# Moving the layer-norm gain and shift of x from VectorE to GpSimd in a two-layer encoder trunk

**Profiler page.** How to read it: one execution, slowest core, us unless ns; L and a number is a source line. 1 busy time by engine, 2 the same in 40 slices (tenths; PEclk the granted TensorE clock), 3 DMA queues, 4 the chain that set the end, 5 groups by cost and what they waited for, 6 DMA issues and landing times.

```text
span 1560.1 us, 17628 instructions
## 1 busy us (share of the span) xinstructions
PE 1396.9 (90%) x6912; PEld 1163.8 (75%) x6912; DVE 1052.4 (67%) x1355; ACT 630.8 (40%) x826; POOL 129.5 (8%) x230
## 2 busy tenths in 40 slices
PE   2899987989889787999979999898998987899996
PEld 2688865968678576888868888687876975688885
DVE  6677766667687647787566876567758766556545
ACT  0544423464543323444324444245544332254441
POOL 4001111001000001010010111100000000000000
PEclk7899998979999888999979999997999997799998
DMA  9587882565435333878737788446453432355652
GB/s 339 177 270 263 297 303 88 171 201 176 149 122 162 122 108 108 268 269 287 268 98 238 263 292 291 156 123 216 140 183 123 155 115 88 102 185 179 213 185 76
DMA packets 193188, 295.19 MB, mean 189 GB/s; under 512 B 13577, under 2 KB 157233, under 8 KB 193105
## 3 DMA queue, kind: packets, MB, share of 16 engines
q1 hardware_dynamic: 172336, 220.43, 43.0%
q0 software_dynamic: 20768, 73.63, 13.8%
HBM read 292.97 MB, written 1.05 MB: 188 GB/s over the span
## 4 chain that ended last, share of the span: by engine, by line
PE 72%; DVE 16%; issue 5%; ACT 3%; DMA 3%; POOL 1%; SPq 0%; DVEq 0%; ACTq 0%
PE pg L773 60%; DMA aw<-in_w_ada_dram 2%; DVE scr L1434 2%; DVE acc L1310 2%; DVE wlo L1279 1%; PE pt L1064 1%; PE pt L1076 1%; PE pt L798 1%; PE pt L1074 1%; PE pt L737 1%; ACT whi L487 1%; DVE acc L1230 1%; DVE stats L1387 1%; DVE x L1381 1%; DVE lnw L1378 1%
## 5 line engine op out<-in xcount | busy, mean ns | idle before, releaser
L1279 DVE TENSOR_TENSOR wlo<-wraw,whi 128x1024 fp32r<-128x1024 f32 (+1 forms) x408 | 487.2, 1202 | 375.3 <-ACT whi L487 374.1
L487 ACT ACTIVATE whi<-wraw 128x1024 fp32r<-128x1024 f32 (+1 forms) x408 | 422.8, 1040 | 524.6 <-PE pg L773 516.2
L773 PE MATMUL pg<-whi,hhi 128*128 128x512 f32 (+1 forms) x1120 | 461.7, 412 | 33.1 <-DVE hlo L1698 14.5
L773 PE MATMUL pg<-whi,hlo 128*128 128x512 f32 (+1 forms) x1120 | 446.1, 398 | 0.0
L773 PE MATMUL pg<-wlo,hhi 128*128 128x512 f32 (+1 forms) x1120 | 445.9, 398 | 0.0
L773 PEld LDWEIGHTS pg<-whi,hhi 128*128 128x128 f32 x1120 | 220.4, 197 | 83.6 <-issue 28.8
L773 PEld LDWEIGHTS pg<-whi,hlo 128*128 128x128 f32 x1120 | 220.2, 197 | 47.7
L773 PEld LDWEIGHTS pg<-wlo,hhi 128*128 128x128 f32 x1120 | 220.8, 197 | 44.6 <-issue 2.9
L1310 DVE SCALAR_TENSOR_TENSOR acc<-aw,sc,acc 128x1024 f32<-128x1024 f32 x128 | 163.9, 1281 | 25.1 <-DMA aw<-in_w_ada_dram 21.9
L773 PE MATMUL pg<-whi,athi 128*128 128x512 f32 x352 | 141.0, 400 | 6.6 <-DVE wlo L1279 5.8
L361 POOL DMA_DIRECT2D aw<-in_w_ada_dram x128 | 68.1, 532 | 882.8 <-DVE acc L1310 875.9
(11 more groups left out here) (305 smaller groups left out, 1227.8 us busy)
## 6 DMA issues: line engine op xcount, KB each, us to landing
wraw<-in_ffn_w_up_dram SPq DMA_DIRECT2D x176, 512.0 KB, 4.8
aw<-in_w_ada_dram POOLq DMA_DIRECT2D x128, 512.0 KB, 5.3
wraw<-in_w_in_dram SPq DMA_DIRECT2D x104, 512.0 KB, 4.8
wraw<-in_ffn_w_down_dram SPq DMA_DIRECT2D x88, 512.0 KB, 4.5
pro<-in_w_ada_dram SPq DMA_DIRECT2D x8, 1024.0 KB, 14.4
wraw<-in_w_branch_dram SPq DMA_DIRECT2D x16, 512.0 KB, 4.5
wraw<-in_w_o_dram SPq DMA_DIRECT2D x16, 512.0 KB, 3.9
lnbc<-in_ln_g_dram POOLq DMA_DIRECT2D x6, 512.0 KB, 5.8
```

The source lines that it names most:

```text
L487: act.activation(whi[:, n % 4, 0:size], wraw[:, q, o:o + size], ACT.Copy).then_inc(S["w_hi"], 1)
L773: ins = pe.matmul(out_ap, a[i], b[j], start=first and n == 0, stop=last and n == 2, skip_group_check=group)
L1279: dve.tensor_tensor(lo, a, whi[:, n % 4, 0:size].bitcast(F32), ALU.subtract).then_inc(S["w_lo"], 1)
```

**Starting point.**

| | before |
|---|---|
| time, median of 3 runs | 1561.88 us (1559.58 to 1563.69) |
| profiled execution: its own time | 1561.88 us |
| profiled execution: span | 1560.1 us |
| TensorE matmul busy | 1396.9 us (90%) |
| VectorE busy | 1052.4 us (67%) |
| ScalarE busy | 630.8 us (40%) |
| GpSimd busy | 129.5 us (8%) |
| chain that ended last | PE 72%, DVE 16%, issue 5%, ACT 3%, DMA 3%, POOL 1% |

**Task.**

```python
for l in range(DEPTH):
    mod = (sc @ w_ada[l] + b_ada[l]).reshape(B, N_SUBLAYERS, 3, D_MODEL)[:, :, :, None, :]
    m = mod[:, 0]
    y = _swiglu(_modulate(x, m), ffn_w_up[l, 0], ffn_w_down[l, 0])
    x = _layer_norm(DEEPNORM_ALPHA * x + 0.5 * (1.0 + m[:, 2]) * y, ln_g[l, 0], ln_b[l, 0])
    m = mod[:, 1]
    y = _mixer(_modulate(x, m), w_in[l], ...)
    x = _layer_norm(DEEPNORM_ALPHA * x + (1.0 + m[:, 2]) * y, ln_g[l, 1], ln_b[l, 1])
    m = mod[:, 2]
    y = _swiglu(_modulate(x, m), ffn_w_up[l, 1], ffn_w_down[l, 1])
    x = _layer_norm(DEEPNORM_ALPHA * x + 0.5 * (1.0 + m[:, 2]) * y, ln_g[l, 2], ln_b[l, 2])
```

**Change tried.** For stages 1 to 5 the four operations (gain and shift of two tiles) go from VectorE's program into GpSimd's, between the modulation loads: ahead of the stage's seventh load, and ahead of nothing in the last stage, which has no loads. The loads of the `lnbc` rows move to the same place, right behind the operations. The final gain and shift, after the last sub-layer, stay on VectorE.

```diff
--- before.py
+++ after.py
@@ -397,6 +397,15 @@
                         pool.wait_ge(S["ln_var"], at("ln_var", NT * s + t + 1))
                         pool.tensor_tensor(rstd[:, t:t + 1], var[:, t:t + 1], mhalf[:, 0:1], ALU.pow).then_inc(S["ln_rstd"], 1)
 
+                def affine(stage):
+
+                    for t in range(NT):
+                        pool.wait_ge(S["ln_xt"], NT * (stage + 1) + t + 1)
+                        pool.wait_ge(S["ln_rows"], 32 * (stage + 1))
+                        pool.tensor_tensor(x[:, t, :], x[:, t, :], lnbc[:, 0, :], ALU.mult).then_inc(S["x_gain"], 1)
+                        pool.wait_ge(S["x_gain"], NT * stage + t + 1)
+                        pool.tensor_tensor(x[:, t, :], x[:, t, :], lnbc[:, 1, :], ALU.add).then_inc(S["x_affine"], 1)
+
                 def stage_loads(s):
 
                     stage = 3 * l + s
@@ -405,12 +414,18 @@
                     if stage < STAGES - 1:
                         clear_columns(stage)
                     for g in range(first, done):
+                        if g == first + 6:
+                            if stage:
+                                affine(stage - 1)
+                                pool.wait_ge(S["x_affine"], NT * stage)
+                            ln_rows(s)
                         if g == KD + ADA_N * stage + 2 * KD - 2:
                             clear_gate(stage)
                         ada_load(g)
-                    if stage:
+                    if stage == STAGES - 1:
+                        affine(stage - 1)
                         pool.wait_ge(S["x_affine"], NT * stage)
-                    ln_rows(s)
+                        ln_rows(s)
 
                 pool.dma_start(prm[:, 0:4], b_forget[l:l + 1, :].broadcast_to((P, HEADS))).then_inc(S["prm_in"], 16)
                 pool.dma_start(prm[:, 4:8], dt_bias[l:l + 1, :].broadcast_to((P, HEADS))).then_inc(S["prm_in"], 16)
@@ -1313,20 +1328,6 @@
                 def ada_range(s):
                     stage = 3 * l + s
                     return [KD + ADA_N * stage if stage else 0, min(KD + ADA_N * (stage + 1), ADA_ALL)]
-
-                def gain(stage, t):
-                    dve.wait_ge(S["ln_xt"], NT * (stage + 1) + t + 1)
-                    dve.wait_ge(S["ln_rows"], 32 * (stage + 1))
-                    dve.tensor_tensor(x[:, t, :], x[:, t, :], lnbc[:, 0, :], ALU.mult).then_inc(S["x_gain"], 1)
-
-                def shift(stage, t):
-                    dve.wait_ge(S["x_gain"], NT * stage + t + 1)
-                    dve.tensor_tensor(x[:, t, :], x[:, t, :], lnbc[:, 1, :], ALU.add).then_inc(S["x_affine"], 1)
-
-                def affine_part(stage, n):
-
-                    if stage >= 0:
-                        (gain, shift)[n % 2](stage, n // 2)
 
                 def ffn(f, s, u0, first):
                     h0 = 2 * u0
@@ -1351,8 +1352,6 @@
                         for g in range(g, min(g + 2, done)):
                             ada(g)
                             g += 1
-                        if 4 <= c < 8:
-                            affine_part(3 * l + s - 1, c - 4)
                     act_mul(f, 0, NCH - 1)
                     act_mul(f, 1, NCH - 1)
                     for h in range(4 * NCH + 3, 2 * FFN_U + (0 if last else 1)):
@@ -1399,7 +1398,8 @@
                         dve.wait_ge(S["ln_rows"], 32 * STAGES)
                         dve.wait_ge(S["ln_x"], at("ln_x", NT * s + t + 1))
                         dve.tensor_tensor(x[:, t, :], x[:, t, :], lnbc[:, 0, :], ALU.mult).then_inc(S["x_gain"], 1)
-                        shift(STAGES - 1, t)
+                        dve.wait_ge(S["x_gain"], at("x_gain", NT * s + t + 1))
+                        dve.tensor_tensor(x[:, t, :], x[:, t, :], lnbc[:, 1, :], ALU.add).then_inc(S["x_affine"], 1)
                     residual(0)
                     moments(0)
                     if 3 * l + s == STAGES - 1:
@@ -1757,8 +1757,6 @@
                             if i >= 4 and half == 0 and g < done:
                                 ada(g)
                                 g += 1
-                            if 21 <= i < 25 and half == 1:
-                                affine_part(3 * l, i - 21)
                             if half == 1 and i in (BR0, BR0 + 1, BR0 + 3):
                                 gated({0: 0, 1: 1, 3: 2}[i - BR0])
                             if (i, half) in ((BR0 + 2, 0), (BR0 + 3, 1)):
```

**After the run.** The edit cost 1.4% of the run time.

The changed kernel took 1584.25 us (median; 1581.44 to 1590.98) beside 1561.89 us (1559.58 to 1563.69) of the kernel before: a ratio of 1.0139, 95% interval 1.0118 to 1.0160, 22.4 us slower. The profiled execution has a span of 1585.3 us.

The account below looks back on a forecast made before the run. The prediction took TensorE to set the time at the old places, so no gain there; 0 + 2 x 1 to 2 + 1 gave about +3 to +5 us, so 1565 us, range 1559 to 1574 us.

Parts of the forecast that it names:

- Freeing VectorE of 24.4 us gains nothing: Old places in mixer and last FFN: TensorE alone sets the time, so removing 20 VectorE operations of 1.22 us gains about 0.
- GpSimd takes 4 to 12 us a stage: Four moved operations per stage on GpSimd: one to three times a 0.97 us fill of 128x1024 each, 4 to 12 us.
- In the FFN this fits: FFN: GpSimd works while waiting for VectorE to use a modulation row; loads, two buffers deep, should still land in time.
- 1 to 2 us for each mixer: Mixer: two VectorE convolution steps on the chain, 1.58 and 1.69 us, may share SBUF access with GpSimd; 1 to 2 us lost.
- About 1 us at the last stage: Last stage: GpSimd starts once x is transposed, beside VectorE's building of the modulated input TensorE awaits; about 1 us lost.
- The strongest way to a slower kernel: Both mixers and last FFN: VectorE held for GpSimd's whole 4 to 12 us, some 8 us each, 24 us, giving 1586 us.

**Why the prediction was wrong.**

The main cause of the 22.4 us: GpSimd's operations read two tiles from SBUF, and while one of them runs, a VectorE operation that also reads two tiles from SBUF does not run beside it but waits for its end. Four such operations of 2.4 us in each of five stages stop the engine that feeds TensorE. With GpSimd's operations cut to 8 columns, in the same order, the kernel took 1563.01 us (before: 1561.23); with fills of the same length in their place 1560.30. So neither the order of the program nor GpSimd's being busy costs time that can be measured: the reads do. In the last FFN two VectorE operations with one large SBUF input were held as well (0.81 to 2.82 us and 0.43 to 1.18 us).

- **"Freeing VectorE of 24.4 us gains nothing" fits the runs.** With the operations gone from VectorE and almost nothing done on GpSimd, in the new order, the ratio to the kernel before was 1.0009 (0.9993 to 1.0025). At the old places the chain of before holds TensorE alone; that a small gain was offset by the new order is not excluded.
- **"GpSimd takes 4 to 12 us a stage" was nearly right.** An operation takes 2.40 us where it does not wait for VectorE; with such waits the four took 11.4 us in a mixer, 10.8 in the last FFN and 12.3 in a middle FFN, a little over the range. By the Trainium skill (GPSIMD Engine Reference, 3.1 Elementwise) a two-input addition of 2048 fp32 elements takes 4497 ns, which gives an estimate of 2.25 us for 1024; the trace has 2.40.
- **"In the FFN this fits", a cost of nothing in the two middle FFNs, is the step that failed.** It asked whether GpSimd has the time and whether the loads land, and that was nearly so. It did not ask what else VectorE does in these 12 us: three `wlo` of 1.22 us each took 10.45 us. TensorE used up what was ready, then waited 3.1 us for VectorE, and the 48 matmuls behind the gap took 12.50 us for 10.94, at a mean granted clock of 0.85 where 1.00 had been: 4.7 us together. With the full operations only in the two middle FFNs the kernel lost 8.8 us, where the forecast had 0.
- **"1 to 2 us for each mixer" had the right place and too small a size.** The forecast put the loss on two engines sharing access to SBUF and gave no length of a wait. The last convolution step took 10.05 us and not 1.69, a loss of 8.4 us: each of its four short operations, 0.48 us of work, waited for a whole operation of GpSimd. Only part reaches the end: with the full operations in the two mixers only, the kernel lost 6.6 us, 3.3 each. The rest comes back behind it, where the same matmuls run at a granted clock of 0.94 to 0.95 and not 0.92 and TensorE is busy 5.4 to 7.8 us less. That is read from traces, with the hold and without, in both mixers; that the idle stretch ahead of it causes the higher clock was not tried.
- **"About 1 us at the last stage" was too small as well.** Four VectorE operations there whose tiles all lie in SBUF lost 6.9 us, ahead of TensorE's first matmuls, and with the full operations only in this stage the kernel lost 6.1 us.
- **The strongest way to a slower kernel that the forecast gave named the mechanism** (VectorE held for GpSimd's whole time) and came to 1586 us, near the 1584.25 measured, but with 8 us at each of three places and none in the FFNs. The parts measured are 8.8, 6.6 and 6.1 us, 21.5 together; the agreement of the total was in part luck.

The Trainium skill (SBUF — State Buffer, Who interferes with whom) says that a VectorE instruction with two SBUF inputs contends with a GpSimd instruction that reads SBUF, not with one that only writes it, and that the port pair the two share is an exclusive lock. The runs agree: 2.56 us in place of 0.48 beside the reading operations, 1.22 us for an operation and 1.67 us for four short ones unchanged beside fills, 0.68 us unchanged beside the reading operations for an operation with one of its two inputs in PSUM.

**What to carry to other kernels.**

Before an elementwise operation goes to GpSimd because VectorE "has enough to do", list the VectorE operations that will run beside it and count those that read two tiles from SBUF: each can lose one whole GpSimd instruction, and a short one loses most (0.48 us became 2.56). An engine that does not appear on the chain at a place may still feed the one that does; freeing it gained nothing that could be measured here, holding it for 12 us in a stage cost 3 to 6 us each time. Cutting each operation into four pieces shortened the hold (the convolution step from 10.04 to 3.56 us) but stretched GpSimd's own time (12.3 to 21 us in an FFN), and the kernel took 1585.85 us; so whatever its program does behind it, here the loads of the next rows, must not be needed by then.

**What the runs showed of the hardware that was not expected.**

- The two engines hold each other up by instruction, in both directions: with 8 columns, work of 0.20 us, GpSimd's first two operations in a middle FFN took 1.01 and 1.07 us beside two `wlo` operations. The turns are not always one for one: its first operation in the mixer took 1.93 us, over the end of a convolution step and the 1.22 us `wlo` behind it.
- Fills, which left the two-input operations alone, went with a longer one-input VectorE operation: `x<-x,mv,rstd` took 1.41 us beside them in the last stage and 0.81 us without. In the kernel before it took 2.26 us once, beside a fill of 128x2048.
- A delay of 8.4 us in a mixer cost 3.3 us, and TensorE's mean granted clock over the rest of the mixer was higher (0.94 to 0.95 for 0.92); a wait of 3.1 us of TensorE in an FFN was followed by a lower one (0.85 for 1.00) and cost 4.4 us a stage. Why the two differ stays open.
